# A two-branch mixer layer on 8 cores: tile 1's rows moved up in the queue, the bias through the rotating banks, the last two tiles' norm in halves, another order of the work

**Trace summary.** One profiled execution on the slowest core, in us unless ns is written; L12 is line 12 of the kernel. 1 busy time (PEld: TensorE's weight loads), 2 busy tenths in 40 slices (PEclk: granted clock), 3 DMA queues, 4 the chain that ended last, 5 costly groups with the idle time before them and its releaser, 6 DMA issues.

```text
span 395.6 us, 8933 instructions; the slowest of 8 cores (390.2 to 395.6 us)
## 1 busy us (share of the span) xinstructions
PE 329.8 (83%) x2784; PEld 235.2 (59%) x2808; DVE 261.1 (66%) x589; ACT 261.6 (66%) x515; POOL 209.3 (53%) x186
## 2 busy tenths in 40 slices
PE   0187759667999999998999899999899999979870
PEld 0066646334776577667766776677648766636630
DVE  1256597663877588588868886867368738897750
ACT  2439858335786498839873987475957983775822
POOL 5210093510177526762776277626992687368365
PEclk9999969868799999999999999999999999999997
DMA  7989999974342421644175315700550043400214
GB/s 194 330 279 226 326 327 247 253 255 130 111 133 81 135 62 53 211 140 146 51 210 178 106 45 191 244 2 2 163 210 5 0 161 109 159 1 2 108 53 159
DMA packets 36624, 57.31 MB, mean 145 GB/s; under 512 B 2786, under 2 KB 20066, under 8 KB 36580
## 3 DMA queue, kind: packets, MB, share of 16 engines
q1 hardware_dynamic: 36580, 56.76, 45.5%
HBM read 42.85 MB, written 13.89 MB: 143 GB/s over the span
## 4 chain that ended last, share of the span: by engine, by line
PE 49%; ACT 12%; issue 11%; DVE 11%; DMA 10%; POOL 4%; SPq 1%; POOLq 1%; DVEq 1%; ACTq 0%
PE bank L321 21%; PE bank L468 12%; PE bank L343 9%; DMA gu<-w_in 4%; DMA xin<-xp 2%; ACT Tt L565 2%; ACT L565 2%; PE bank L306 2%; ACT mixT L701 2%; DMA Kh<-w_in 2%; DVE w_in_sb L765 2%; SPq L1157 1%; DMA s0buf<-s 1%; DVE bb L806 1%; DVE stat L837 1%
## 5 line engine op out<-in xcount | busy, mean ns | idle before, releaser
L321 PE MATMUL bank<-hT,w_in_sb 128*128 128x256 bf16 x1280 | 154.9, 279 | 5.3 <-ACT s0b L583 2.9
L321 PEld LDWEIGHTS bank<-hT,w_in_sb 128*128 128x128 bf16 x1280 | 125.9, 100 | 25.7 <-issue 6.3
L468 PE MATMUL bank<-w_out_sb,mixT 128*128 128x512 bf16 x263 | 61.2, 379 | 3.3 <-ACT gu L635 1.3
L343 PE MATMUL bank<-w_in_sb,hT 128*128 128x512 bf16 x257 | 61.6, 387 | 1.6 <-ACT gu L635 0.5
L1107 POOL TENSOR_TENSOR rso<-rso,mhalf 128x4 f32<-128x4 f32 x17 | 17.4, 1022 | 52.5 <-DVE rso L934 52.5
L468 PEld LDWEIGHTS bank<-w_out_sb,mixT 128*128 128x128 bf16 x272 | 25.8, 98 | 32.5 <-issue 4.8
L343 PEld LDWEIGHTS bank<-w_in_sb,hT 128*128 128x128 bf16 x272 | 26.2, 99 | 29.9 <-issue 3.0
L1122 POOL TENSOR_TENSOR xres<-xres,gf_bc 128x1024 f32<-128x1024 f32 x17 | 40.0, 2353 | 6.9 <-ACT xres L708 6.9
L656 ACT ACTIVATE vhat<-gv,vrs 128x512 bf16<-128x512 f32 x16 | 13.0, 811 | 37.6 <-DVE vrs L850 37.6
L1141 POOL TENSOR_TENSOR mixT<-t,gu 128x512 bf16<-128x512 bf16 x16 | 19.5, 1221 | 32.5 <-DVE t L954 32.2
L978 DVE TENSOR_TENSOR xres<-bank,xres 128x512 f32<-128x512 f32 x34 | 23.4, 689 | 12.0 <-PE bank L468 11.7
(11 more groups left out here) (171 smaller groups left out, 663.8 us busy)
## 6 DMA issues: line engine op xcount, KB each, us to landing
xin<-xp SPq DMA_DIRECT2D x16, 512.0 KB, 5.3
xres<-xp SPq DMA_DIRECT2D x16, 512.0 KB, 4.2
yp<-xres SPq DMA_DIRECT2D x16, 512.0 KB, 3.0
xres<-w_in SPq DMA_DIRECT2D x20, 256.0 KB, 7.3
s0buf<-s SPq DMA_DIRECT2D x16, 256.0 KB, 3.1
ss_o<-s0buf SPq DMA_DIRECT2D x16, 256.0 KB, 3.3
mixT<-w_in SPq DMA_DIRECT2D x8, 256.0 KB, 8.5
s0buf<-w_in SPq DMA_DIRECT2D x5, 256.0 KB, 6.6
```

What stands on the lines that cost most here:

```text
L321: mm = e.matmul(banks[bk][:, bl * 256:(bl + 1) * 256], w_in_sb[:, c, col:col + 128], hT[r % 2][:, c, :], start=(c == 0), stop=(c == 7))
L343: mm = e.matmul(banks[bk][:], src[:, c, :], w_in_sb[:, c, 512 * g:512 * g + 512], start=(c == 0), stop=(c == 7))
L468: mm = e.matmul(banks[bk][:], mixT[yo(i) % 2][:, c, :], w_out_sb[:, c, 512 * hf:512 * hf + 512], start=(c == 0), stop=(c == 7))
```

**Old kernel.**

| what | before |
|---|---|
| time, median of 3 runs | 396.66 us (396.25 to 398.61) |
| the profiled execution's own time | 397.3 us |
| its span on the slowest core (core 2) | 395.6 us |
| spans of the 8 cores | 390.2 to 395.6 us |
| busy PE | 329.8 us (83%) |
| busy ACT, DVE | 261.6 us (66%), 261.1 us (66%) |
| busy POOL | 209.3 us (53%) |
| chain that ended last: PE, ACT, DVE, DMA, POOL, issue | 49%, 12%, 11%, 10%, 4%, 11% |

**Task.**

```python
h = rms_norm(x, norm_g)                                  # 1024 wide
q, f, i, z_a, u, v, z_b = split(h @ w_in)                # 7 groups of 512 columns
forget = lb + (1 - lb) * sigmoid(f);  k = 1 - forget
S_t = diag(forget_t) S_(t-1) + k_t i_t^T;  o_t = S_t^T silu(q_t)      # 4 heads of 128, in chunks
o_a = rms_norm(o, hgrn_norm_g) * silu(z_a)
v_n = layer_norm(gelu(v))                                # of the last chunk also an output
o_b = gelu(u) * (causal(w_s) @ v_n + b_s) * silu(z_b)    # in chunks of 128 rows
y = rms_norm(x + concat[o_a, o_b] @ w_out, final_norm_g)
```

**Change tried.** In the queue of transfers the mask comes first, tile 1's rows come ahead of the first eight weight slices, and the broadcast constants come behind the last ones. The products of the spatial bias take two of the rotating banks in place of the banks of the scores and of the recurrence's output. For the last two tiles the squares are taken for each half of the row as it comes, and the two sums are added; the scaled and gained output is made in halves, one by ACT and POOL as before, the other by one operation on DVE, and each half has its own store. The last v output's gain and bias are applied on POOL in place of DVE. The lists of all five engines are put in another order, at the start, in the turns and at the end.

```diff
+LAST = (NTILE_P - 2, NTILE_P - 1)
...
+        ssh = sbn(2, "ssh", [128, 1])
...
-                for bk, W32, row, done in ((SC, WcT32, bsrow, t_cP), (OB, WbdT32, bsrowS, t_cS)):
-                    take(bk)
+                for key, W32, row, done, read in ((("C", 0), WcT32, bsrow, t_cP, a_cP), (("C", 1), WbdT32, bsrowS, t_cS, a_cS)):
+                    bk = proj_bank(key)
+                    freed[bk] = (read, 1)
                     e.matmul(banks[bk][:], ones1[:], row, start=True, stop=False)
                     for h in range(4):
                         mm = e.matmul(banks[bk][:, hs(h)], b_bc[:, hs(h)], W32[:, hs(h)], start=False, stop=(h == 3))
                     mm.then_inc(done, 1)
-                freed[SC], freed[OB] = (a_cP, 1), (a_cS, 1)
...
-            xT(0), xT(1), F(0, 0), xT(SI), F(0, 1), FS(), QS(), Q(0, 0), Q(0, 1), ZA(0, 0), ZA(0, 1), ZAS(), ZBS(), ZB(0, 0), US(), ZB(0, 1)
-            U(0, 0), scores_sample(), U(0, 1), V(0), V(1), V(SI), I(0), scores(0), xT(2), I(1), I(SI), xT(3), F(1, 0), F(1, 1), prepare(), o_u(0)
-            scores(1), state(1, 0), ZA(1, 0), Q(1, 0), onT(0), state(1, 1), mix(0), Q(1, 1), o_u(1), ZA(1, 1), mix(1), out(0, 0), ZB(1, 0), ZB(1, 1)
-            out(0, 1), state(1, 2), xT(4), onT(1), U(1, 0), U(1, 1), state(1, 3), V(2), out(1, 0), V(3), out(1, 1), xT(5), I(2), I(3)
+            xT(0), xT(1), F(0, 0), F(0, 1), xT(SI), FS(), Q(0, 0), QS(), ZA(0, 0), Q(0, 1), ZA(0, 1), ZAS(), ZBS(), ZB(0, 0), ZB(0, 1), US()
+            U(0, 0), U(0, 1), scores_sample(), V(0), V(1), V(SI), I(0), xT(2), I(1), scores(0), I(SI), xT(3), F(1, 0), F(1, 1), prepare(), scores(1)
+            mix(0), o_u(0), Q(1, 0), state(1, 0), ZA(1, 0), Q(1, 1), onT(0), state(1, 1), o_u(1), ZA(1, 1), ZB(1, 0), mix(1), out(0, 0), ZB(1, 1)
+            onT(1), out(0, 1), state(1, 2), xT(4), U(1, 0), U(1, 1), state(1, 3), V(2), out(1, 0), V(3), xT(5), I(2), out(1, 1), I(3)
             for r in range(2, NR - 1):
                 (a, b), (c, d), (n0, n1), s = TILES[r - 1], TILES[r], following(r), SI if r == SQ else None
-                o_turn(r), mix(s), F(r, 0), scores(a), F(r, 1), scores(b), o_u(a), onT(s), state(r, 0), ZA(r, 0), Q(r, 0), out(s, 0), mix(a)
-                out(s, 1), Q(r, 1), onT(a), state(r, 1), o_u(b), ZA(r, 1), ZB(r, 0), mix(b), out(a, 0), out(a, 1), ZB(r, 1), state(r, 2), onT(b)
-                U(r, 0), U(r, 1), xT(n0), V(c), state(r, 3), out(b, 0), V(d), I(c), out(b, 1), xT(n1), I(d)
-            F(7, 0), scores(12), F(7, 1), o_u(12), Q(7, 0), scores(13), Q(7, 1), mix(12), I(14), onT(12), V(14), o_u(13), mix(13), I(15), out(12, 0)
-            out(12, 1), onT(13), V(15), out(13, 0), out(13, 1), U(7, 0), scores(14), ZB(7, 0), U(7, 1), o_u(14), scores(15), ZA(7, 0), mix(14)
-            ZB(7, 1), o_u(15), ZA(7, 1), onT(14), mix(15), out(14, 0), onT(15), out(14, 1), out(15, 0), out(15, 1)
+                o_turn(r), mix(s), F(r, 0), scores(a), F(r, 1), scores(b), o_u(a), onT(s), state(r, 0), mix(a), Q(r, 0), ZA(r, 0), out(s, 0)
+                out(s, 1), Q(r, 1), onT(a), state(r, 1), o_u(b), ZB(r, 0), mix(b), ZA(r, 1), out(a, 0), out(a, 1), ZB(r, 1), state(r, 2), onT(b)
+                U(r, 0), xT(n0), U(r, 1), V(c), state(r, 3), out(b, 0), V(d), I(c), out(b, 1), xT(n1), I(d)
+            scores(12), F(7, 0), o_u(12), F(7, 1), scores(13), Q(7, 0), Q(7, 1), mix(12), onT(12), I(14), o_u(13), out(12, 0), mix(13), V(14)
+            onT(13), out(12, 1), V(15), I(15), out(13, 0), out(13, 1), scores(14), U(7, 0), o_u(14), U(7, 1), scores(15), ZB(7, 0), mix(14)
+            ZA(7, 0), ZB(7, 1), o_u(15), ZA(7, 1), mix(15), onT(14), out(14, 0), onT(15), out(14, 1), out(15, 0), out(15, 1)
...
-                e.activation(mixT[y % 2][:].rearrange("p c t -> p (c t)"), xres[y % 3][:], AF.Square, accum_out=ssf[y % 2][:]).then_inc(a_fsq, 1)
+                scratch = mixT[y % 2][:].rearrange("p c t -> p (c t)")
+                if i in LAST:
+                    e.activation(scratch[:, 512:1024], xres[y % 3][:, 512:1024], AF.Square, accum_out=ssf[y % 2][:]).then_inc(a_fsq, 1)
+                else:
+                    e.activation(scratch, xres[y % 3][:], AF.Square, accum_out=ssf[y % 2][:]).then_inc(a_fsq, 1)
+
+            def fsh(i):
+
+                y = yo(i)
+                w.wait_ge(v_res, 2 * y + 1)
+                w.wait_ge(t_out, 2 * y + 1)
+                e.activation(on[y % 2][:], xres[y % 3][:, 0:512], AF.Square, accum_out=ssh[y % 2][:]).then_inc(a_fsh, 1)
...
-                e.activation(xres[y % 3][:], xres[y % 3][:], AF.Copy, scale=rsf[y % 2][:]).then_inc(a_fsc, 1)
+                o = xres[y % 3][:, 0:512] if i in LAST else xres[y % 3][:]
+                e.activation(o, o, AF.Copy, scale=rsf[y % 2][:]).then_inc(a_fsc, 1)
...
-                e.activation(C_P[:], banks[SC][:], AF.Copy).then_inc(a_cP, 1)
+                e.activation(C_P[:], psum(("C", 0)), AF.Copy).then_inc(a_cP, 1)
                 w.wait_ge(t_cS, 1)
-                e.activation(C_S[:], banks[OB][:], AF.Copy).then_inc(a_cS, 1)
...
-            cast(7, 0), vh(1), xsq(3), cast(7, 1), cast(8, 0), vh(SI), F(1, 0), cast(8, 1), F(1, 1), xsq(4), s0c(1, 0), spatial_bias(), ln(1)
-            s0c(1, 1), osq(0), oq(1, 0), ZA(1, 0), oq(1, 1), s0c(1, 2), Q(1, 0), Q(1, 1), osq(1), ZA(1, 1), exps(1), ZB(1, 0), ZB(1, 1), oq(1, 2)
...
+            gvv(SI), cast(7, 1), xsq(3), cast(8, 0), F(1, 0), cast(8, 1), F(1, 1), vh(1), vh(SI), xsq(4), spatial_bias(), s0c(1, 0), ln(1), osq(0)
+            Q(1, 0), s0c(1, 1), oq(1, 0), Q(1, 1), ZA(1, 0), s0c(1, 2), oq(1, 1), osq(1), ZA(1, 1), exps(1), ZB(1, 0), ZB(1, 1), oq(1, 2), s0c(1, 3)
...
-            fsq(11), F(7, 0), fsc(11), F(7, 1), osq(12), ln(7), Q(7, 0), Q(7, 1), osq(13), exps(7), gvv(14), fsq(12), gvv(15), vh(14), fsc(12)
-            fsq(13), U(7, 0), vh(15), U(7, 1), osq(14), ZB(7, 0), fsc(13), ZB(7, 1), ZA(7, 0), osq(15), ZA(7, 1), fsq(14), fsc(14), fsq(15), fsc(15)
...
+            fsq(11), F(7, 0), osq(12), F(7, 1), fsc(11), Q(7, 0), Q(7, 1), ln(7), osq(13), exps(7), gvv(14), fsq(12), gvv(15), fsc(12), fsq(13)
+            U(7, 0), vh(14), osq(14), fsc(13), U(7, 1), ZB(7, 0), vh(15), ZB(7, 1), ZA(7, 0), osq(15), ZA(7, 1), fsh(14), fsq(14), fsh(15), fsc(14)
+            fsq(15), fsc(15)
...
-                if i not in (SI, NTILE_P - 1):
-                    return
-                k = 1 if i == SI else 2
+                if i != SI:
+                    return
                 t = gv[xo(i) % 2]
-                w.wait_ge(a_vout, k)
+                w.wait_ge(a_vout, 1)
...
+            def yh(i):
+
+                y = yo(i)
+                w.wait_ge(g_rsf, y + 1)
+                w.wait_ge(d_const, 48)
+                o = xres[y % 3][:, 512:1024]
+                e.scalar_tensor_tensor(o, o, rsf[y % 2][:], gf_bc[:, 512:1024], ALU.mult, ALU.mult).then_inc(v_yh, 1)
...
+                if i in LAST:
+                    w.wait_ge(a_fsh, i - LAST[0] + 1)
+                    e.tensor_tensor(ssf[y % 2][:], ssf[y % 2][:], ssh[y % 2][:], ALU.add).then_inc(v_yh, 1)
+                    w.wait_ge(v_yh, 2 * (i - LAST[0]) + 1)
                 e.tensor_scalar(rsf[y % 2][:], ssf[y % 2][:], 1.0 / D, EPS, ALU.mult, ALU.add).then_inc(v_rsf, 1)
...
-            spb(12), rf(11), sc(12), kks(7), rs(12), sc(13), upd(12), onn(12), spb(13), scan(7), t1f(12), mixA(12), E(7), rs(13), t1f(13), I(14)
-            add(12, 0), onn(13), upd(13), I(15), mixA(13), add(12, 1), spb(14), rf(12), bn(14), add(13, 0), vr(14), bn(15), add(13, 1), sc(14)
-            rf(13), vr(15), vout(15), sc(15), rs(14), upd(14), onn(14), spb(15), t1f(14), upd(15), rs(15), mixA(14), onn(15), t1f(15), add(14, 0)
-            mixA(15), add(14, 1), rf(14), add(15, 0), add(15, 1), rf(15)
+            spb(12), sc(12), upd(12), rf(11), rs(12), kks(7), sc(13), onn(12), spb(13), t1f(12), mixA(12), scan(7), rs(13), E(7), onn(13), t1f(13)
+            I(14), add(12, 0), upd(13), add(12, 1), mixA(13), spb(14), rf(12), bn(14), bn(15), add(13, 0), add(13, 1), I(15), sc(14), vr(14), rf(13)
+            upd(14), spb(15), sc(15), rs(14), vr(15), t1f(14), onn(14), upd(15), rs(15), mixA(14), onn(15), t1f(15), add(14, 0), mixA(15)
+            add(14, 1), rf(14), add(15, 0), yh(14), add(15, 1), rf(15), yh(15)
...
+                n = 512 if i in LAST else D
+                e.tensor_tensor(xres[y % 3][:, 0:n], xres[y % 3][:, 0:n], gf_bc[:, 0:n], ALU.mult).then_inc(g_y, 1)
+
+            def vout_last():
+
+                t = gv[xo(NTILE_P - 1) % 2]
+                w.wait_ge(a_vout, 2)
+                w.wait_ge(d_const, 48)
+                w.wait_ge(d_prep, 80)
+                e.tensor_tensor(t[:], t[:], g_bc[:], ALU.mult).then_inc(g_vout, 1)
+                w.wait_ge(g_vout, 1)
+                e.tensor_tensor(t[:], t[:], b_bc[:], ALU.add).then_inc(g_vout, 1)
...
-            fpow(11), yg(11), rpow(12), mixB(12), rpow(13), mixB(13), gK(7), gKh(7), gQ(7), fpow(12), vpow(14), vpow(15), yg(12), fpow(13), rpow(14)
```

(93 more changed lines are left out.)

8 lines of the change are left out of this document (3 added, 5 removed).

**Estimate beforehand.** The weight stream was taken to bound the kernel up to about 90 us, PE the turns, and the last tile's norm, unoverlapped, the end. Gains 2 + 1.1 + 1 + 1.7 + 0.3, about 6 us, from 396.66 to 390.5 us, range 385.5 to 396.

**After the run.** Run time went up by 1.5%.

The changed kernel took 403.0 us (median; 399.62 to 412.95), the kernel before 397.17 us beside it. The ratio is 1.0146 with a 95% interval of 1.0107 to 1.0185: slower by about 5.8 us, where 6 us less had been forecast. In two of the experiments (PE, ACT and DVE put back; gain one place later) the cores of one die, 4 to 7, had stretches at a granted clock of 0.81 in nearly every turn, so there turns are read from cores 0 to 3 alone, and the first of the two has no ratio.

The account below looks back on a forecast made before the run.

Parts of the forecast that it names:

- The new order of the turns: In the turns, bound by PE: reordering the lists counted as zero, since only 2 of 50 us are PE idle.
- The strongest way to the other side: Turns: mix, ZA and projections change places; 1.5 us PE stall in each of five, 398 us; chance of slower 0.07.
- the rival's sum: Five turns: 7.5 us lost to PE stall against 6 won, giving 398 us; chance of slower 0.07.
- At the start 2 us: Start: tile 1's rows land earlier and constants move behind the weights; 2 us counted of about 4 us idle DMA time.
- the bias copies: Between the state's landing and the next logarithm: copies leave the path, 0.58 us for the first, about 1.1 for both.
- The idle transfer time from 60 to 90 us: Weight stream at the start: DMA idle 0.14 of 30 us, about 4 us, of which 2 us were counted as won.
- the v output leaving DVE: Near the end: two DVE passes of 0.70 us each leave DVE and the last tiles' squares go ahead; 1 us won.
- the halves: Tail: halving takes the scale from 1.15 to about 0.6 us and POOL's gain from 2.34 to about 1.2; 1.7 us.
- the smaller store: At the end: a store of half the size may give 0.3 us.

Follow-up runs that it names:

- PE, ACT and DVE put back: Changed kernel with the turns' lists of PE, ACT and DVE as before; no kernel ratio; cores 0 to 3: 392.9 us against 392.1 before, 1.002.
- gain one place later: Changed kernel with POOL's gain multiplication of tile z in the turns moved behind the power of tile a; 397.09 us, 0.9978 of the kernel before.

**Why the prediction was wrong.**

The main cause of the 5.8 us: in the new order of POOL's list in the turns, the final gain multiplication of a tile (the last one of the turn before the previous one) starts just ahead of DVE's key operations (four, which make k from the forget gate), and DVE stands still until it is over. The keys took 2.96 us in place of 1.38 in turns 2 to 5. With that one operation moved by one place in POOL's list, behind its neighbour, and all else as changed, the kernel took 397.09 us, 0.9978 of the kernel before, where the changed kernel took 403.0 us, 1.0146 of it. In the kernel before, with the same operation moved to the early place, the keys took 2.95 us, turns 3 and 4 grew by 1.0 us each and the whole kernel by 0.5%. So a part of the loss goes with the new order of the other engines and with the clock, and no run parts these two.

The keys lie on the path of a turn: tanh of the last projection, keys, logarithm, table load, first eviction, and with it the bank of the product of keys and values that updates the state on PE. So PE's wait ahead of that product grew from 0.7 to 2.0 us. The Trainium skill ("SBUF — State Buffer", "Who interferes with whom") states that DVE and GpSimd (POOL) share a pair of SBUF ports as an exclusive lock, and that of a DVE tensor_scalar in a mode that uses both ports and a GpSimd operation, whichever issues second blocks fully until the other is over. The traces agree: the first key took 1.99 us where the others took 0.4, and it ended 0.15 us after POOL's 2.36 us multiplication. The mode itself no trace shows.

- The new order of the turns was counted as zero, since PE is idle for only 2 of 50 us there. This is the step that failed. Idle PE time bounds what a better order can win; it says nothing of what a worse one can lose. With the lists of turns 2 to 6 put back as before, and the rest as changed, the kernel took 395.02 us (0.9924 of the kernel before), so their order cost 2.2%; 1.7% came back with the one operation moved by one place.
- The strongest way to the other side was that mix, ZA and the projections, which change places, bring 1.5 us of PE stall in each of five turns: 7.5 us lost, 398 us. The size per turn was near: at full clock turn 3 took 1.5 us more than with the operation moved, and 1.1 us more than before. The place was wrong: the lists of PE and ACT were suspected, and those were as new in the kernel that took 0.9978. POOL's list, where the cause stood, isn't in the prediction. The trace of before had held the evidence: in its turn 7 the keys took 2.96 us, beside a gain multiplication that had begun 0.5 us earlier. That turns 2 to 6 together lost 7.5 us, the rival's sum, is chance: turn 2 lost 4.4 us and turn 5 nothing.
- The range ended at 396 and the time was 403.0, because the stall did not come alone. At the end of waits of 2.0 to 2.1 us PE's clock fell to its lower level (0.50 in the 2 us behind the one of turn 3, 0.96 over turn 2 on all 8 cores), and turn 3 took 41.7 to 42.0 us on cores where it fell, 40.4 to 40.5 where it didn't. With the operation moved by one place the waits were 1.1 to 1.4 us and no core fell to the lower level in turns 2 to 6. In turns 3 and 4 the falls come to about 1.6 us on an average core, an estimate from the seven cores that fell in one of them (1.3 to 3 us each); in turn 2 all cores fell, so there is no core to compare with.
- At the start 2 us were forecast, and 1.1 us from the bias copies. Not refuted, and not measured well either: the end of turn 1 came 4.3 us earlier, order allowed for, but two executions of the old start differ by 2.3 us (129.3 and 131.6). With the lists of turns 2 to 6 put back, the end of turn 6 came 2.4 us earlier than before. The idle transfer time from 60 to 90 us, from which the 2 us were reckoned, is still there: the share stayed at 0.86.
- Near the end 1 us was forecast from the v output leaving DVE. Not seen: turn 7 was 2.0 us longer than before in the changed kernel, and 1.6 to 1.7 us longer in the two kernels that differ from it in turns 2 to 6 alone (their lists put back, or the one operation moved). The trace shows why: in the new order of turn 7 POOL's power of tile 13 took 2.09 us in place of 1.02 beside an operation of DVE, PE waited 3.2 us behind it (its longest wait there was 1.8 before), and the clock fell at the end of this wait on seven of the 8 cores. At the very end the v output's gain ran on POOL while DVE made tile 14's half, which took 1.68 us in place of 0.75, and the last residual sum waited behind it. All of this is read from traces; no run took it away.
- At the tail 1.7 us were forecast from the halves and 0.3 us from the smaller store. The halves are right: from the last residual sum to the end 9.1 us in place of 10.8. That is 1.7 of the 2.0 us, and no run shows the store's 0.3: from the end of the last gain multiplication to the end of the span it was 3.4 us before and 3.5 after (medians of the cores).

What remains open: why the clock falls in some turns and on some cores and not in others behind waits of the same length, what its falls cost in turn 2, and what the waits of turn 7 cost one by one.

**What to carry to other kernels.**

Before an operation moves on POOL, look at what DVE does in that stretch: a DVE operation on the critical path that stands still behind POOL delays the path, however idle POOL is. Here 1.6 us of standstill cost 1.0 us of a turn in the old order of the other engines and 1.5 us in the new one. Read the longest time of a repeated operation beside its usual one (1.99 against 0.4 us here): such a pair in the kernel before names the collision ahead of any run. And an early place can be needed for another reason. Here the store of that tile stands ahead of the next loads in the one list of transfers: with the multiplication moved far back the keys were as fast as before, and yet the kernel took 1.0174 of the time before. So try a move by one place, and not only the way back to where it was.
